# A two-layer hybrid attention encoder on one core: queries in whole score buffers, the first tile's scores between the last gate products, the final normalisation inside attention

**Profile.** One profiled execution on the slowest core, in us unless ns is written; L12 is line 12 of the kernel. 1 busy time (PEld: TensorE's weight loads), 2 busy tenths in 40 slices (PEclk: granted clock), 3 DMA queues, 4 the chain that ended last, 5 costly groups with the idle time before them and its releaser, 6 DMA issues. The chain is left out here.

```text
span 1514.6 us, 19828 instructions
## 1 busy us (share of the span) xinstructions
PE 1366.2 (90%) x6364; PEld 772.9 (51%) x6364; DVE 950.9 (63%) x2699; ACT 663.8 (44%) x1667; POOL 153.2 (10%) x190
## 2 busy tenths in 40 slices
PE   7999999799879899998899999988996998999981
PEld 3545555466545445554555545555664444555450
DVE  3456568867645677876235564887775556777743
ACT  2234356655543344444113344666554433445332
POOL 1010123300000000000001011331000000000003
PEclk9999999899979999999899999998997999999996
DMA  7103300313131211113331150002314111111106
GB/s 219 48 26 99 115 21 1 111 44 84 62 99 56 77 36 57 57 50 119 107 120 37 33 182 29 0 27 100 77 65 126 56 56 56 57 56 56 36 5 260
DMA packets 90650, 110.70 MB, mean 73 GB/s; under 512 B 24032, under 2 KB 62656, under 8 KB 90560
## 3 DMA queue, kind: packets, MB, share of 16 engines
q1 hardware_dynamic: 90560, 109.54, 23.0%
HBM read 83.86 MB, written 25.76 MB: 72 GB/s over the span
## 5 line engine op out<-in xcount | busy, mean ns | idle before, releaser
L893 PE MATMUL score_ps<-w_slot,work 128*128 128x512 f32 x512 | 229.9, 603 | 14.8 <-issue 14.8
L1139 ACT ACTIVATE work<-bias,neg_trial 128x768 bf16<-128x768 f32 (+2 forms) x192 | 198.0, 1035 | 91.0 <-DVE neg_trial L1425 91.0
L1429 DVE TENSOR_SCALAR_CACHE_REDUCE work<-bias,trial 128x384 f32<-128x384 f32 (+3 forms) x256 | 226.0, 883 | 6.9
L893 PE MATMUL out_bm_ps<-w_slot,hT 128*128 128x512 f32 (+1 forms) x480 | 201.0, 572 | 4.9 <-ACT work L1242 4.9
L1297 ACT COPY work<-turn_ps 128x512 f32<-128x512 f32 (+1 forms) x102 | 57.9, 575 | 265.9 <-PE turn_ps L878 265.2
L893 PEld LDWEIGHTS score_ps<-w_slot,work 128*128 128x128 f32 x512 | 95.9, 192 | 135.4 <-issue 135.2
L893 PE MATMUL out_a_ps<-w_slot,hT 128*128 128x256 f32 (+2 forms) x480 | 155.6, 477 | 0.0
L893 PEld LDWEIGHTS out_bm_ps<-w_slot,hT 128*128 128x128 f32 x480 | 88.9, 190 | 100.7 <-issue 100.3
L981 PE MATMUL score_ps<-hT,w_slot 128*128 128x352 f32 x448 | 135.2, 460 | 1.4 <-ACT gate_raw L1261 1.4
L1277 ACT ACTIVATE hT<-hT,neg_top 128x128 f32<-128x128 f32 (+8 forms) x144 | 116.5, 811 | 16.6 <-DVE neg_top L1556 16.5
L1331 POOL TENSOR_TENSOR work<-work,norm_sb 128x512 f32<-128x512 f32 (+1 forms) x32 | 37.4, 1170 | 843.6 <-DMA norm_sb<-norm_scratch 843.6
(11 more groups left out here) (193 smaller groups left out, 1869.0 us busy)
## 6 DMA issues: line engine op xcount, KB each, us to landing
w_slot<-in_w_in_dram SPq DMA_DIRECT2D x8, 2048.0 KB, 9.1
work<-gate_scratch SPq DMA_DIRECT2D x16, 512.0 KB, 5.0
x_scratch<-gate_raw SPq DMA_DIRECT2D x16, 512.0 KB, 3.5
gate_raw<-in_x_prompt_dram SPq DMA_DIRECT2D x14, 512.0 KB, 3.7
norm_sb<-norm_scratch SPq DMA_DIRECT2D x56, 128.0 KB, 2.9
gate_raw<-x_scratch SPq DMA_DIRECT2D x14, 512.0 KB, 3.5
gate_scratch<-gate_raw SPq DMA_DIRECT2D x16, 264.0 KB, 3.2
gate_scratch<-gate_raw SPq DMA_DIRECT2D x8, 528.0 KB, 2.7
```

The lines of the kernel that those rows point to most:

```text
L893: last = nc.tensor.matmul(out[:, 0:cols], lhs(k), w[:, k, 0:cols], start=(k == 0), stop=(k == KD - 1))
L1139: ins = nc.scalar.activation(signs[c][0:r, 0:NKEYS[t]], bias[0:r, KEY_OFF[t]:KEY_OFF[t + 1]], ACT.Sign, bias=neg_trial[0:r, i:i + 1], accu ...
L1429: linked(nc.vector.tensor_scalar(tie_a[0:ROWS[t], 0:NKEYS[t]], scored(c), value[0:ROWS[t], c:c + 1], None, ALU.is_ge, ALU.add, accum_out=c ...
```

**Timings so far.**

- time, median of 3 runs: 1515.72 us (1515.17 to 1523.28)
- profiled execution, its own time: 1516.38 us
- its span: 1514.6 us
- mean granted TensorE clock: 0.965
- TensorE matmul busy: 1366.2 us (90%)
- VectorE busy: 950.9 us (63%)
- ScalarE busy: 663.8 us (44%)
- GpSimd busy: 153.2 us (10%)
- gate products of 352 columns (L981) into score_ps: 135.2 us busy for 448 records, 0.30 us each; 48 records make a block, 14.4 us
- GpSimd product over 128x512 f32 (L1331), mean: 1.17 us
- issue to landing: store of x (512 KB), load of x (512 KB), load of a gate tile (512 KB): 3.5, 3.5, 5.0 us

**Reference program.**

```python
for l in range(2):
    h = rms_norm(x, g_norm[l])                       # 1024 prompt rows and 32 sample rows
    a_q, a_k, a_v, i_q, i_k, i_w, b_q, b_k, b_v, m_q, gate = project(h, w_in[l], pos)
    o_a = dsa_block(...)      # 8 heads, each query reads the top 256 keys by the indexer's score
    o_b = swa(...)            # 4 heads, sliding window of 128 keys with sinks
    o_m = memory_attend(...)  # 4 heads over 256 memory tokens
    x = x + (concat(o_a, o_b, o_m) * silu(gate)) @ w_out[l]
y = rms_norm(x, g_final)      # mean of squares over the 1024 columns, then rstd and g_final
```

**Modification.** It does four things. (1) Queries of tiles 1 to 8 are projected into whole score buffers, so one ScalarE copy step takes a whole tile and the banks that the gates write are free of them; the order of the 32 search steps shifts, three of them behind each gate block until they are used up. (2) The four score steps of tile 0 use the two transpose banks instead of the score buffers, and small probability buffers of their own; they, their divisions and the sample tile's extra scores stand between the thirds of the last two gate blocks. (3) Half of tile 0's gates is read back before the last gate block. (4) In the last layer each tile is normalised as soon as its output product has been added: squares on ScalarE, the two full-width products on GpSimd (VectorE for tile 7 and the sample tile; the latter's four column quarters are summed by a small product), and y is stored in the place of x. The final block and its barrier are gone.

```diff
-    return [("QK", i, j) for j in range(2 * chunks_of(i) if ITEMS[i][1] == "A" else 1)]
+    return [("QK", i, j) for j in range(2 * chunks_of(i) if ITEMS[i][1] == "A" and ITEMS[i][0] else 1)]
...
+    out, masks, ends = [[] for _ in plan], [[] for _ in plan], [[] for _ in plan]
...
+        ends[out1 + 2].append(("Y", t - 1))
...
-    steps, waiting, mixes = [("DIVIDE", 0)] + early + [("EXTRA",)], [], []
+    steps, waiting, mixes = [], [], []
     for b, groups in enumerate(plan):
-        steps += out[b] + masks[b] + [("ADD",) + s[1:] for s in out[b]]
+        steps += out[b] + masks[b] + [("ADD",) + s[1:] for s in out[b]] + ends[b]
         steps += scores[b]
         for i, g in groups:
-            if ITEMS[i][0] == 0 and g == 0 and i:
-                steps.append(("DIVIDE", i))
...
-    return steps + [("HEAD", 0), ("HEAD", 1)] + [s for t, c in ((NT - 1, 1), (SMP, 0)) for s in (("OUT", t, c), ("ADD", t, c))]
+    return steps + [("HEAD", 0), ("HEAD", 1)] + [s for t, c in ((NT - 1, 1), (SMP, 0)) for s in (
+        ("OUT", t, c), ("ADD", t, c), ("Y", t))] + [("Y_SUM",)]
...
-        steps += [("QUERIES", t, 0)] + [("QUERIES", t, 1)] * (t < SMP) + [("QUERIES_T", t - 1)] + [("COUNT",)] * 2
+        steps += [("QUERIES", t, half) for half in range(halves(t))] + [("COUNT",), ("QUERIES_T", t - 1), ("COUNT",)]
     for f in range(KD):
-        if f == KD - 1:
-            steps += [("QK", 0, 0)]
-        steps.append(("GATE", f))
+        between = {KD - 2: [[("QK", 0, 0)], [("QK", 1, 0), ("DIVIDE", 0)], [("QK", 2, 0), ("DIVIDE", 1)]],
+                   KD - 1: [[("QK", 3, 0), ("DIVIDE", 2)], [("DIVIDE", 3), ("EXTRA",)], []]}.get(f, [[]] * 3)
+        for c in range(3):
+            steps += [("GATE", f, c)] + between[c]
         if f == 0:
             steps.append(("QUERIES_T", SMP))
-        steps += [("COUNT",)] * min(3 if f in (0, 3) else 2, SEARCH_STEPS - steps.count(("COUNT",)))
+        steps += [("COUNT",)] * min(3, SEARCH_STEPS - steps.count(("COUNT",)))
...
+        elif s[0] == "QUERIES" and s[2] == 0:
+            score[s[:2]] = u
+            u += 1
...
+        for q in range({"NORM": 2, "CACHE": 1, "MEM_T": 1, "KEYS_T": 2, "QUERIES_T": 2, "PT": 1, "EXTRA": 2, "QK": 2 * first_qk
...
+                        if f == KD - 2:
+                            gates_stored(KD // 2)
+                            sp.wait_ge(act_counted, SEARCH_STEPS)
+                            gate_load(0, slice(0, 4))
...
+                        parts = x_parts(t)
+                        if layer == DEPTH - 1:
+                            if t < NT - 1:
+                                sp.wait_ge(y_scaled[0], t + 1)
+                                y = y_prompt[0, t * P:(t + 1) * P, :]
+                            else:
+                                sp.wait_ge(y_scaled[1], t - NT + 2)
+                                y = y_prompt[0, t * P:(t + 1) * P, :] if t < SMP else y_sample[0]
+                            parts = ([(x_sb[t % 2][:, :], y)] if t < SMP else
+                                     [(x_sb[0][DEC * j:DEC * (j + 1), 0:256], y[:, 256 * j:256 * (j + 1)])
+                                      for j in range(4)])
+                        for tile, rows in parts:
                             sp.dma_start(rows, tile).then_inc(x_stored[t % 2], 16)
...
+                            if step in PROJ_USE:
+                                out, full = projection_bank(step), proj_full
+                            elif half == 0:
+                                out, full = score_buffer(step[:2])[:, 0:512], score_full
+                            else:
+                                out, full = score_ps[SCORE_USE[step[:2]] % 2][:, 512:1024], score_full
...
-                            if f == 0:
+                            f, c = step[1:]
+                            if f == c == 0:
                                 pe.wait_ge(gate_w0_loaded, 16)
-                            else:
+                            elif c == 0:
                                 for b in range(1 if f < 4 else 2):
                                     pe.wait_ge(w_loaded[b], 16 * (3 if layer and b == 0 else 2))
                             if f < 2:
-                                for half in range(halves(SMP - 1)):
-                                    projection_taken(pe, "QUERIES", SMP - 1, half)
-                                projection_taken(pe, "QUERIES", SMP, 0)
-                            score_buffer(step)
+                                queries_taken(pe, 0)
+                            if c == 0:
+                                score_buffer(step[:2])
                             at = P * (f % 4)
-                            w = w_slot[f // 4][:, :, at:at + P] if f else gate_w0
-                            for c, o in enumerate(gate_banks(f)):
-                                for k in range(KD):
-                                    last = nc.tensor.matmul(o, w[:, k, :], hT_v[:, k, THIRD * c:THIRD * (c + 1)],
-                                                            start=(k == 0), stop=(k == KD - 1))
-                            last.then_inc(score_full, 1)
+                            w, o = w_slot[f // 4][:, :, at:at + P] if f else gate_w0, gate_banks(f)[c]
+                            for k in range(KD):
+                                last = nc.tensor.matmul(o, w[:, k, :], hT_v[:, k, THIRD * c:THIRD * (c + 1)],
+                                                        start=(k == 0), stop=(k == KD - 1))
+                            if c == 2:
+                                last.then_inc(score_full, 1)
...
+                        elif kind == "QK" and step[1] < FIRST_ITEMS:
+                            i = step[1]
+                            what, g = ITEMS[i][1:]
+                            banks = first_banks(step)
+                            for q in range(2):
+                                turn_taken(pe, ("QUERIES_T", SMP) if i == 0 else ("QK", i - 1, 0), q)
+                            for pair in range(2):
+                                for u in range(2):
+                                    rows = slice(HD * u, HD * (u + 1))
+                                    w = N_MEM if what == "M" else P
+                                    k = (akT[rows, 0:P] if what == "A" else bkT[rows, 0:P] if what == "B" else
+                                         mkT[rows, 0, pair, :])
+                                    q = (aqT[rows, 2 * g + pair, 0:P] if what == "A" else
+                                         (bqT if what == "B" else mqT)[rows, pair, 0:P])
+                                    last = nc.tensor.matmul(banks[u][:, w * pair:w * (pair + 1)], q, k,
+                                                            start=True, stop=True)
+                                    if pair == 1:
+                                        last.then_inc(turn_full, 1)
...
+                                for f in (KD - 2, KD - 1):
+                                    scores_taken(pe, ("GATE", f))
...
+                        elif kind == "Y_SUM" and layer == DEPTH - 1:
+                            pe.wait_ge(y_squared, TILES)
+                            nc.tensor.matmul(score_buffer(step)[:, 0:1], same_row[:, :], sumsq[:, SMP:SMP + 1],
+                                             start=True, stop=True).then_inc(score_full, 1)
...
+                        elif kind == "Y" and layer == DEPTH - 1:
+                            t = step[1]
+                            cols = slice(0, D_MODEL if t < SMP else 256)
+                            for c in range(2 if t < SMP else 1):
+                                scores_taken(act, ("OUT", t, c))
+                            if t:
+                                act.wait_ge(y_squared, t)
+                            nc.scalar.activation(gate_sb[t % 2].rearrange("p k n -> p (k n)")[:, cols], x_sb[t % 2][:, cols],
+                                                 ACT.Square, accum_out=sumsq[:, t:t + 1]).then_inc(y_squared, 1)
...
+                        elif kind == "Y" and layer == DEPTH - 1:
+                            t = step[1]
+                            if t < SMP:
+                                pool.wait_ge(y_squared, t + 1)
+                                nc.gpsimd.tensor_scalar(meansq[:, t:t + 1], sumsq[:, t:t + 1], 1.0 / D_MODEL, EPS,
+                                                        ALU.mult, ALU.add).then_inc(y_mean, 1)
+                                pool.wait_ge(y_mean, t + 1)
+                                nc.gpsimd.tensor_tensor(rstd[:, t:t + 1], meansq[:, t:t + 1], half_neg[:, 0:1], ALU.pow
+                                                        ).then_inc(y_rstd, 1)
+                            if t == 0:
+                                pool.wait_ge(final_loaded[0], 16)
+                            if t < NT - 1:
+                                pool.wait_ge(y_rstd, t + 1)
```

(133 more changed lines are left out.)

138 lines of the change are left out of this document (75 added, 63 removed).

**Effect.** The edit saved 4.5% of the run time.

| | before | after |
|---|---|---|
| median | 1517.9 us of 4 runs (1515.17 to 1523.28) | 1451.92 us of 4 runs (1446.41 to 1456.78) |
| ratio, 95% interval | | 0.9552 [0.9525, 0.9578] |
| profiled execution, its span | 1516.38 us, 1514.6 us | 1446.41 us, 1444.6 us |
| mean granted TensorE clock | 0.965 | 0.989 |
| TensorE matmul busy | 1366.2 us (90%) | 1351.7 us (94%) |

The ratio makes 1447.8 us of the 1515.72 us that the forecast started from: 68 us gained, where 54 were forecast (the two medians differ by 66 us). In the strips of the page after (busy tenths in 40 slices, and the granted clock), both dips of TensorE at the change from gates to attention are gone, and so is the empty last slice.

What follows compares the result with a forecast made beforehand. TensorE was taken to bound the kernel except at three kinds of place: 1515.7 us less 15 (queries to gates), 19 (gates to attention) and 25 (the end), plus 5 given back, about 1462 us; range 1450 to 1476.

Steps and rivals of the forecast that it cites:

- the clock term: Change from gates to attention: besides the idle time taken back, another 1 us or so comes from the clock.
- Of the 12 idle us I take 8 to 9 back: Gates to attention: tile 0's softmax runs under gate products, saving 8 to 9 us; with the clock, about 19 us over two layers.
- three search steps per gate block: Last gate blocks: steps of about 5 us each against 14.4 us a block fit barely and end before the last block.
- About 15 us: Queries to gates: the first gate product no longer waits 7.6 us for the sample tile's query copy; about 15 us, two layers.
- Gain 25 us: The end: the 31.5 us behind the last addition shrink to about 6 us of work for the sample tile.
- Given back: I take 5 us: Layer 1: squares, two GpSimd passes (about 2.3 us each) and later stores delay loads, and GpSimd slows VectorE; 5 us lost.
- The way to slower: Normalising, store and reload, about 16 us, exposed at each of seven tiles: 113 us against 59 gained, giving 1570 us; slower 0.02.

Runs made afterwards that it cites:

- late scores and fillers: Changed kernel with tile 0's scores put back behind the gates, plus unread products (6, 3 and 3) ahead of transposes of tile 0's later items: 1475.82 us, ratio 0.9702.

**Why the prediction fell short.**

Forecast were 1462 us and a gain of 54 us; measured was a ratio of 0.9552, which is 1447.8 us or 68 us, below the range's low end of 1450 us. (The median of the new kernel's own runs, 1451.92 us, came out just inside.) The direction was right, and the time changed in the places that it named. The failed step is the clock term: it put about 1 us a layer on the products that ran at a lowered clock, and about 8 us were measured. Stretches below are read from one profiled execution of each kernel.

- **Main cause of the outcome.** TensorE, 90% busy, had three places where it stood idle or ran at a lowered clock, and the change filled or removed all three: 25.0 us at the end (the reload and normalisation behind the last addition), 31.5 us (15.6 and 15.9) between the first gate product of each layer and its first output product, half of it idle time and half the same products done faster, and 21 us (10.5 and 10.8) in the queries and ahead of the gates. 5.2 us in the last attention and 2.9 us at the start were paid back.
- **The failed step: "another 1 us or so comes from the clock".** The profile before had shown a granted clock of 0.76 and 0.71 in the 35 us around the change from gates to attention, and the prediction priced little but the idle time there. From the first gate product to tile 0's output product the same products (534 and 537 records) took 140.0 us before and 132.2 us after (140.2 and 132.1 in layer 1): 7.8 us a layer of faster work. 2.8 us of it are the first 16 gate products (32 records), right behind the 7.6 us wait for the query copy (12.40 us before, 9.63 us after); for these the prediction had no clock term at all. The other 5.0 us lie behind them, mainly at the change to attention. With the kernel before left as it was, but unread products put into its waits, the clock stayed at 1.00 and it became 13 us faster (ratio 0.9912 [0.9881, 0.9942]) without a wait taken away; in its trace this stretch of layer 0 was 7.9 us shorter. So the clock term is about 8 us a layer and not 1, some 13 us more over both layers, and that is nearly the whole of the 14 us that the forecast lacked; two smaller misses, 6 us more ahead of the gates and 2.9 us lost at the start, pull in opposite directions.
- **"Of the 12 idle us I take 8 to 9 back".** Right in size: idle time fell from 13.6 to 5.8 us, 7.8 us. What was expected to eat the rest, the last gates' store and reload, did not; the largest part of the remaining 5.8 us is a new wait of 5.1 us that the prediction did not see when it said that three search steps per gate block fit barely and end before the last block. A step takes 5.2 us in both traces where nothing holds it up, so three take 15.7 us against the 14.4 us of a block, and the search falls behind the gates. It does end ahead of the last block, but the second score step stands one block earlier, at 378.8 us, and VectorE reaches the first one's scores only at 382.7 us, behind the search.
- **"About 15 us" for queries to gates.** 21 us measured. The wait of 7.6 us went in each layer, and with it four stops of 0.8 us in and behind the query tiles that the prediction had not counted. The parts don't simply add up, though: with the gates made to wait for the last query copy again (4.9 us a layer), the changed kernel took 1462.17 us (ratio 0.9612, 9 us slower), and 1.8 us of each layer's wait behind the search went in exchange, while the first gate products took 2.2 us more.
- **"Gain 25 us" at the end.** Right: from tile 7's last output product to the end it took 43.9 us before and 19.0 us after, the part behind the last addition 5.7 us (6 forecast).
- **"Given back: I take 5 us".** Right in size for the profiled execution, and probably too low for others. The last attention took 289.7 us before and 294.9 us after, 3.3 us of the difference idle time of TensorE and 1.9 us slower work. In the traces of three variants of the changed kernel, whose edits all lie ahead of this stretch (scores put back, the same with unread products, gates that wait for the last query copy), it took 300.4, 300.5 and 300.6 us, at a mean granted clock of 0.97 where the two others had 0.99; so the new ending costs 5 to 11 us there, and no run shows what decides between them. GpSimd's two full-width passes took 2.85 and 2.40 us. The 2.3 us forecast for each doubled a mean of 1.17 us, into which four products over other shapes had been mixed; those over 128x512 alone took 1.27 us. No run tells how much is due to VectorE's work (194.8 to 203.5 us busy); no stop of TensorE on a late load of x shows among its waits.
- **Not forecast: 2.9 us at the start.** Seven dependent selections on GpSimd that build the small matrix for the sample tile's sum run from 9.4 to 12.5 us, and TensorE's first transpose, held back by the start block's common end, moved from 10.6 to 13.1 us. That is read from the two traces; no run took the selections away.
- **The way to slower**, a whole chain of normalising, storing and reloading exposed at each tile for 113 us, did not happen; 5 to 11 us was all.

With the changed kernel's scores put back behind the gates it took 1479.87 us (ratio 0.9728), so their new place is worth 27 us (up to 6 us of it may come from the two transpose banks, which the late scores wait for and the kernel before did not use for them). About a third of the gain in time is clock: in the stretch from the first gate product to tile 0's output product that kernel had 137.5 us busy and 15.4 us idle, the changed one 132.2 and 5.8. Putting unread products into the waits of the kernel with late scores gained 4 us (1475.82 us), within the intervals; the clock had fallen there (0.50 from 400 to 407 us) before the first of them ran.

What the Trainium skill says in "TensorE: Matmul & The Clock Gate", section "What's actually happening", is that the default state is throttled and activity releases the throttle. The traces agree: 1.00 in place of 0.68 and 0.75 followed from added products alone. Its section "Terms" prices the penalty as throttled time times one less the ratio. An estimate by it is 10.8 us for the 153.6 us at a mean clock of 0.93 and 1.4 us for the 138.0 us at 0.99, so 9.4 us between them, against 7.8 us measured; TensorE was idle for part of the slow time, and the measurement decides.

**What to carry to other kernels.**

Where a stretch shows idle time and a lowered granted clock together, price both: the wait that goes, and the products around it that then run at full rate. Moving latency-bound work of the next stage under the last products of this one buys both, as long as the engines it needs have finished their own queue by then; look up when they do before choosing the slot. A few unread products in a wait are a quick test of the clock's share. In the kernel before they kept it at 1.00; in the kernel with late scores, where three short stops stood ahead of them, they came after it had fallen. And compare more than one execution: the same stretch took 294.9 us in one trace and 300.4 to 300.6 us in three others.

**What the runs showed of the hardware.**

- Added unread products alone made the kernel before 13 us faster, ratio 0.9912 [0.9881, 0.9942]. The granted clock held 1.00 while the DMA engines were 0.96 busy, so the transfers in the same stretch did not lower it.
- With late scores and fillers the granted clock fell to a mean of 0.83 from 398 to 400 us and 0.50 from 400 to 407 us, where TensorE's stops were 1.8, 1.2 and 1.2 us long, between small products; a wait of 5.1 us in the changed kernel was followed by 0.57 from 383.9 to 386 us.
- Six products of 512 columns took 7.24 us at a mean granted clock of 0.73 (405.7 to 412.9 us) and 5.32 us where it held at 1.00.
- A GpSimd pass over 128x1024 f32 by a per-row scalar took 2.85 us, longer than the 2.40 us of the pass that multiplies by a second tensor.
